# A prologue that projects the unnormalised input and applies the row scale afterwards

## The chip, the cores and the metric

The kernel runs on one core of a Trainium2 chip. The metric is the device time of one execution in microseconds (us), and the median over the runs shown. The engines are TensorE (PE in the rows; PEld is its weight load), VectorE (DVE), ScalarE (ACT), GpSimd (POOL) and SyncE (SP), which here only starts transfers. SBUF is the on-chip working memory of 128 partitions, PSUM the eight banks that TensorE writes.

## The reference

Two blocks over one sequence of 512 tokens and 1024 channels, all in float32. Only the start of the first block matters here:

```
h = rmsnorm(x, norm1_g)            # x * rsqrt(mean(x*x) + 1e-6) * norm1_g, per token
hg_q, hg_f, hg_i, hg_g, ... = split(h @ w_in)
o_hg = hgrn2_scan(silu(hg_q), log(lb + (1 - lb) * sigmoid(hg_f)), hg_i)   # 8 heads of 128
```

Behind it come an mLSTM, a state-space branch, gates, a feed-forward block, and a second block with dilated attention and a short convolution. The norm's factor is one number for each token, so that `(x * rs) @ w` and `(x @ w) * rs` are the same up to rounding.

## The kernel before

Everything is kept transposed: channels on partitions, the 512 tokens along the free axis. A "tile" is a projection onto 128 output channels: eight blocks of 128 input channels, three TensorE instructions for each (`project`, L462, L465, L466), because each float32 operand is split in a rounded high part and the rest: wh x high, wh x rest, wl x high. So one tile is 24 matmuls of 128x512. The weights of tile j come as a "slab" of 512 KB (`raw`, four slots); `wh` is the rounded slab, `wl = raw - wh` overwrites `raw`. From slab 4 on ScalarE makes `wh` (L990) and GpSimd makes `wl` in two halves (L422, `slab_lo`); tile j + 4 can be loaded when tile j has been used.

The program order is written out by hand for each engine, with semaphores between them. The prologue before the change: SyncE loads the input `xs` in four groups of 128 tokens, the slabs 0 to 3 and the transposed input `xT` (needed only late). ScalarE sums the squares of each group (L1000) and makes the token factor (L1004, L1006). VectorE scales the group (`xn`, L1546). TensorE turns it by 24 and then 8 transposes into PSUM banks (L487, L500). ScalarE writes `hh`, the rounded part of the normalised transposed input (L1013); VectorE writes the rest `hl` from PSUM and `hh` (L1553). GpSimd makes the first slabs' `wl`, and `wh` of the slabs 2 and 3 (L432). TensorE also makes the bias row of the second block's attention there (L493). Then come the tiles 0 to 3, the four projections of head 0 of the hgrn2 branch (forget, query, gate, value).

Unit u of that branch works on head u while TensorE projects the four tiles of head u + 1: unit 0 beside tiles 4 to 7, unit 1 beside 8 to 11. Between half tiles TensorE does small pieces of the unit (`hg_half`, `hg_level`, L563); level j needs what `hg_update` (VectorE, L1720, L1726, L1735) and `hg_keep` (ScalarE) have made. Unit 0 on VectorE begins with `hg_pairs` (L1742, L1743). The norm factor is in `hh` and `hl` already, so that the tile results are only copied or clamped out of PSUM (`clamp_f` on VectorE, `copy_turned` and `copy_out` on ScalarE).

Of the kernel before, what the change touches and what calls it, by code (L numbers as in the profile page):

```python
# [65 lines left out]
DN_SHIFT = 16  # L66
O2_PAIRS = ((0, 1), (2, 4), (5, 6), (3, 7))
# [59 lines left out]
def build(nc, slabs, x, xt, par_d, const_d, onehot_d, bias_scratch, out):  # L127
    with ExitStack() as ctx:
        start = -(-nc.sbuf_base // 64) * 64

        def arena(at):
# [33 lines left out]
        hl = sb("hl", [P, KT, T], F32R)  # L165
        area = sb_pos[0]
# [7 lines left out]

        csh = mx("csh", [P, T], F32R)
# [13 lines left out]
        names = """params_in ident_in onr_set masks_in x_in0 x_in1 x_in2 x_in3 onehot_in pre_hi slab_hi slab_split slab_used acc_free0 acc_free1 zero_set  # L189
            pre_h1 xt_in pro_sq pro_rs pro_n pro_tr nrm_rs nrm_h nrm_hi nrm_lo lt_sq lt_add lt_hi lt_lo lt_ss lt_step x2_done lb_step  # L190
            wb_mm wb_ev wb_out wb_in row_step row_act row_mm row_ev row_a row_done rnm_done
            conv_step
            hg_silu hg_e hg_l hg_f hg_k hg_t hg_c hg_tr hg_v hg_kt hg_lv hg_z hg_pd hg_ph hg_pl hg_sl hg_at hg_stp
# [185 lines left out]
        def _(sp):  # L379
# [31 lines left out]
        def _(pool):  # L411
# [13 lines left out]
            pool.wait_ge(S["pro_n"], NB)  # L425
            pool.wait_ge(S["pre_hi"], 1)
            slab_lo(0)
            pool.wait_ge(S["pre_h1"], 1)
            slab_lo(1)
            for j in (2, 3):  # L430
                pool.wait_ge(slab_in[j], 16)
                pool.tensor_tensor(slab(wh, j), slab(raw, j), zero[:, 0:1].broadcast_to([P, KT * P]), ALU.add  # L432
                                   ).then_inc(S["pre_hi"], 1)
                pool.wait_ge(S["pre_hi"], j)
                slab_lo(j)
            with pool.Fori(1, N_SLABS // 4) as it:
# [9 lines left out]
        def _(pe):  # L446
            mm = pe.matmul

            def project(j0, it=None, k=0, src=(hh, hl), n=KT, base=0, t0=None, first=True, last=True,
                        ready=(), order=(), lo=None, late=None):  # L450

                t0 = j0 if t0 is None else t0
                bank, s = acc[t0 % 2], j0 % 4
                pe.wait_ge(S["slab_split"], lin(2 * (j0 + 1), it, 2 * k) if lo is None else lo)
                if first:
                    wait(pe, acc_free[t0 % 2], lin(t0 // 2, it, k // 2))
# [26 lines left out]
            pe.wait_ge(S["ident_in"], 16)  # L483
            for b in range(NB):
                pe.wait_ge(S["pro_n"], b + 1)
                for f in range(6):
                    ins = pe.transpose(blk(psum[2 + f], b), xn[:, b, f * P:(f + 1) * P], ident)  # L487
                    if b == NB - 1:
                        ins.then_inc(S["pro_tr"], 1)
# [6 lines left out]
            def turn_in(f):

                pe.wait_ge(S["nrm_lo"], f - 5)
                for b in range(NB):
                    ins = pe.transpose(blk(psum[2 + f % 6], b), xn[:, b, f * P:(f + 1) * P], ident)  # L500
                ins.then_inc(S["pro_tr"], 1)

            def first(f):

                project(J_HG, order=(f,), first=f == 0, last=f == KT - 1, ready=[(S["nrm_hi"], f + 1)],
                        late=(S["nrm_lo"], f + 1), lo=1 if f < KT // 2 else 2)

            def second(f):

                project(J_HG + 1, order=(f,), first=f == 0, last=f == KT - 1, lo=3 if f < KT // 2 else 4)  # L510

            first(0)
            first(1)
            turn_in(6)
            first(2)
            turn_in(7)
            pe.wait_ge(S["wb_ev"], 2)
            for f in range(3, KT):
                second(f - 3)
                first(f)  # L520
            for f in range(KT - 3, KT):
                second(f)
            for i in range(2, 4):
                project(J_HG + i)
# [1939 lines left out]
```

## Time and profile before

| | |
|---|---|
| median of 3 runs | 1536.94 us (1536.77 to 1536.98) |
| span of the profiled execution | 1535.2 us |
| PE busy | 1521.4 us (99%) |
| DVE, ACT, POOL busy | 807.2, 728.0, 650.1 us |
| granted TensorE clock | 1.00 of full in every stretch |

The span runs from the first to the last instruction of the profiled execution. Its own run time was not recorded beside the span; the shown runs' median is 1.7 us above the span.

### The profile page before, as it was taken

The page shows a single profiled execution, that of the slowest core. Times are in us where ns is not written, and L with a number is a line of the kernel's source. Part 1 is how long each engine was busy: PE and PEld are TensorE (multiplying, and loading weights), DVE is VectorE, ACT ScalarE, POOL GpSimd, SP SyncE. Part 2 cuts the span into 40 slices and gives each one's busy share as a digit, 9 for nine tenths or more (in the row PEclk, how much of TensorE's full clock was granted, in tenths as well). Part 3 has the DMA queues.
Part 4 walks back from the last instruction along what each step waited for, and adds up shares of the span by engine and source line. Part 5 has one row for each costly group of instructions (what it writes and reads, how often), then busy time and mean ns, then how long its engine had stood idle before and what let it go on. Part 6 is the DMA issues. An engine that isn't in the chain of part 4 may idle for free.

```text
span 1535.2 us, 21454 instructions
## 1 busy us (share of the span) xinstructions
PE 1521.4 (99%) x7444; PEld 1254.8 (82%) x7444; DVE 807.2 (53%) x1384; ACT 728.0 (47%) x1162; POOL 650.1 (42%) x497
## 2 busy tenths in 40 slices
PE   7999999999999999999999999999999999999999
PEld 6888888888888888877878888888888887778777
DVE  4677777243466632576642445555542245656771
ACT  6667665323444442365654344444443344445551
POOL 5434333444333354433344444444455544334332
PEclk9999999999999999999999999999999999999999
DMA  6222222233222223222223333333333344222222
GB/s 244 83 70 81 70 69 81 85 96 96 69 76 76 72 95 98 80 83 69 71 81 97 98 96 97 97 98 99 100 96 101 106 134 155 69 83 69 69 70 96
DMA packets 39368, 140.89 MB, mean 92 GB/s; under 512 B 4280, under 2 KB 4792, under 8 KB 39296
## 3 DMA queue, kind: packets, MB, share of 16 engines
q1 hardware_dynamic: 37664, 134.89, 28.0%
q10 hardware_dynamic: 1632, 5.01, 0.8%
q8 instruction: 49, 0.80, 0.2%
q14 instruction: 23, 0.19, 0.0%
HBM read 137.76 MB, written 2.13 MB: 91 GB/s over the span
## 4 chain that ended last, share of the span: by engine, by line
PE 95%; DVE 3%; issue 1%; ACT 0%; DMA 0%; SPq 0%; DVEq 0%
PE bank L462 27%; PE bank L466 27%; PE bank L465 27%; PE bank L947 3%; PE bank L563 1%; PE bank L697 1%; PE bank L865 1%; PE bank L845 1%; PE bank L854 1%; DVE unit L1705 1%; DVE s_p L1971 1%; PE bank L666 0%; PE bank L616 0%; DVE s_e L1961 0%; PE bank L938 0%
## 5 line engine op out<-in xcount | busy, mean ns | idle before, releaser
L422 POOL TENSOR_TENSOR wl<-raw,wh 128x512 fp32r<-128x512 f32 x490 | 646.1, 1341 | 867.6 <-ACT wh L990 855.9
L462 PE MATMUL bank<-hh,wh 128*128 128x512 f32 x904 | 359.5, 398 | 0.0
L466 PE MATMUL bank<-hh,wl 128*128 128x512 f32 x904 | 352.7, 390 | 0.0
L465 PE MATMUL bank<-hl,wh 128*128 128x512 f32 x904 | 352.3, 390 | 0.0
L462 PE MATMUL bank<-yh,wh 128*128 128x512 f32 x800 | 314.7, 393 | 0.4 <-DVE au L2157 0.4
L466 PE MATMUL bank<-yh,wl 128*128 128x512 f32 x800 | 311.7, 390 | 0.0
L465 PE MATMUL bank<-yl,wh 128*128 128x512 f32 x800 | 311.5, 389 | 0.0
L990 ACT ACTIVATE wh<-raw 128x1024 fp32r<-128x1024 f32 x241 | 252.8, 1052 | 112.4 <-DMA raw<-slabs 112.1
L466 PEld LDWEIGHTS bank<-hh,wl 128*128 128x128 f32 x904 | 169.7, 188 | 36.3
L462 PEld LDWEIGHTS bank<-hh,wh 128*128 128x128 f32 x904 | 169.9, 188 | 35.5 <-issue 2.2
L465 PEld LDWEIGHTS bank<-hl,wh 128*128 128x128 f32 x904 | 170.0, 188 | 33.5
L462 PEld LDWEIGHTS bank<-yh,wh 128*128 128x128 f32 x800 | 150.2, 188 | 36.4 <-issue 5.5
L466 PEld LDWEIGHTS bank<-yh,wl 128*128 128x128 f32 x800 | 150.2, 188 | 31.3
L465 PEld LDWEIGHTS bank<-yl,wh 128*128 128x128 f32 x800 | 150.3, 188 | 30.4
L2100 DVE TENSOR_TENSOR f_t<-bank,rsn 128x512 f32<-128x512 f32 x44 | 30.4, 692 | 110.8 <-PE bank L466 108.4
L462 PE MATMUL bank<-fh,wh 128*128 128x512 f32 x176 | 68.5, 389 | 0.0
L465 PE MATMUL bank<-fl,wh 128*128 128x512 f32 x176 | 68.5, 389 | 0.0
L466 PE MATMUL bank<-fh,wl 128*128 128x512 f32 x176 | 68.5, 389 | 0.0
L2063 DVE TENSOR_TENSOR xT<-xT,bank 128x512 f32<-128x512 f32 x16 | 11.0, 688 | 99.0 <-PE bank L466 99.0
L1705 DVE SCALAR_TENSOR_TENSOR unit<-bank,par,unit 128x511 f32<-128x511 f32 (+2 forms) x72 | 53.9, 749 | 2.6
L1414 ACT ACTIVATE f_g<-f_t,par 128x512 f32<-128x512 f32 x22 | 18.0, 817 | 67.5 <-DVE f_t L2100 67.4
L1524 ACT ACTIVATE a_l<-a_l,a_st 128x512 f32<-128x512 f32 x32 | 23.2, 725 | 55.2 <-DVE a_st L2202 55.2
(349 smaller groups left out, 1905.4 us busy)
## 6 DMA issues: line engine op xcount, KB each, us to landing
raw<-slabs SPq DMA_DIRECT2D x245, 512.0 KB, 3.5
wb<-bias_scratch ACTq DMA_DIRECT2D x1, 3584.0 KB, 13.7
xs<-x SPq DMA_DIRECT2D x4, 512.0 KB, 5.7
xT<-xt SPq DMA_DIRECT2D x4, 512.0 KB, 12.2
out<-a_l SPq DMA_DIRECT2D x4, 256.0 KB, 4.6
out<-au SPq DMA_DIRECT2D x3, 256.0 KB, 2.0
con<-consts ACTq DMA_DIRECT2D x1, 767.0 KB, 6.8
oneh<-onehot SPq DMA_DIRECT2D x1, 256.0 KB, 9.3
```

The source lines that it names most:

```text
L422: pool.tensor_tensor(slab(wl, i, half), slab(raw, i, half), slab(wh, i, half).bitcast(F32), ALU.subtract).then_inc(S["slab_split"], 1)
L462: mm(bank[:, :], wh[:, s, b, :], xh, start=first and i == 0, stop=False)
L465: mm(bank[:, :], wh[:, s, b, :], xl, start=False, stop=False)
L466: ins = mm(bank[:, :], wl[:, s, b, :], xh, start=False, stop=last and i == len(order) - 1)
L563: ins = mm(dims((b3, b2)[j % 2], a * P // 2, (P, 2), (1, P // 2)), blk(zk[j % 3], a), dims(zq[j % 4], P * a + h, (2 * P - h, 2), (2 * h, n ...
L697: ins = mm(bank[64 * v:64 * v + 64, o:o + n], s_x[:, b, h + v, :], s_p[v][:, a:a + n], start=k == 0, stop=k == len(parts) - 1)
L947: ins = mm(bank[:, :], w[u][:, n * T + b * P:n * T + (b + 1) * P], v[:, k, :], start=i == 0 and n == 0 and c == 0, stop=i == 3 and n == 1 ...
L990: A(wh[:, i].rearrange("p k f -> p (k f)"), raw[:, i].rearrange("p k f -> p (k f)"), ACT.Copy).then_inc(S["slab_hi"], 1)
L1414: A((f_g, f_v)[v][p][:, :], f_t[v][:, :], ACT.Identity, scale=pc("fcw", lin(3 * NF * v + 3 * p + 2, it, 6)), bias=pc("fcb", lin(p + NF * v ...
L1524: A(a_l[i % 4][:, :], a_l[i % 4][:, :], ACT.Exp, bias=a_st[:, i, 0:1], accum_out=a_st[:, i, 1:2]).then_inc(S["at_ex"], 1)
L1705: ins = STT(dst[:, s:], bank[:, 0:T - s], pc(w, 4 * i + k), dst[:, s:], ALU.mult, ALU.add)
L2100: TT(f_t[v][:, :], acc[j0 % 2][:, :], rsn[:, :], ALU.mult).then_inc(acc_free[j0 % 2], 1)
```

## The change

The normalised copy of the input goes; so do `xs`, `xn`, its squares and all 32 transposes of the prologue. Instead:

- SyncE loads `xT` first, in portions of 1, 2, 2 and 3 blocks of 128 channels, then slabs 2 and 3 and the one-hot table. ScalarE's queue starts the parameters and the slabs 0 and 1 in halves.
- ScalarE writes `yh`, the rounded `x * norm1_g` (`raw_in`), and the squares of `xT`; VectorE writes the rest `yl` (`raw_low`), adds the squares up (`raw_sum`), and makes `wh` of slabs 0 and 1 in halves (`first_hi`). GpSimd makes `wl` of each of these halves as it comes.
- TensorE projects tiles 0 to 7 from `yh`, `yl`. Ahead of the last block of tiles 0 and 1 it sums the squares over the channels by two matmuls with ones; ScalarE makes the token factor `rs1` of them.
- VectorE takes the results of tiles 0 to 7 out of PSUM times `rs1` (`scale_f`, `scale_turned`, `scale_out`).
- During unit 0 GpSimd multiplies `xT` by `rs1` (`hs`, eight instructions), ScalarE rounds that to `hh` (`scale_in`) and VectorE makes `hl` (`scale_rest`), which tile 8 and all later ones read.

The diff, cut to its core:

```diff
+XT_PARTS = ((0, 1), (1, 3), (3, 5), (5, 8))
@@ SyncE
-            for b in range(NB):
-                sp.dma_start(xs[:, b, :], ...).then_inc(S[f"x_in{b}"], 16)
-            for j in range(4):
-                load(j, j, 0)
...
+            for g in range(len(XT_PARTS)):
+                load_xt(g)
+            for j in (2, 3):
+                load(j, j, 0)
@@ GpSimd
-            pool.wait_ge(S["pro_n"], NB)
-            pool.wait_ge(S["pre_hi"], 1)
-            slab_lo(0)
-            pool.wait_ge(S["pre_h1"], 1)
-            slab_lo(1)
+            for half in range(2):
+                for j in range(2):
+                    pool.wait_ge(S["pre_h"], 2 * half + j + 1)
+                    pool.tensor_tensor(slab(wl, j, half), slab(raw, j, half), slab(wh, j, half).bitcast(F32), ALU.subtract
+                                       ).then_inc(S["slab_split"], 1)
...
+            pool.wait_ge(S["raw_rs"], 5)
+            for i in range(4):
+                for f in (2 * i, 2 * i + 1):
+                    pool.tensor_tensor(hs[:, f, :], xT[:, f, :], rs1[:, :], ALU.mult).then_inc(S["nrm_x"], 1)
+                pool.wait_ge(S["slab_hi"], i + 1)
+                slab_lo(i)
@@ TensorE
+            for f in range(KT):
+                first(f)
+                second(f)
+                if f == KT - 2:
+                    pe.wait_ge(S["onr_set"], 1)
+                    pe.wait_ge(S["raw_rs"], 2)
+                    mm(b7[:, :], onr[:, :], dph[:, 0:T], start=True, stop=False)
+                    mm(b7[:, :], onr[:, :], dpl[:, 0:T], start=False, stop=True).then_inc(S["raw_rs"], 1)
+            project(J_HG + 2, src=(yh, yl), to=b6)
+            project(J_HG + 3, src=(yh, yl))
@@ ScalarE
+            for half in range(2):
+                for j in range(2):
+                    load_half(j, half)
...
+                    A(yh[:, f, :], xT[:, f, :], ACT.Identity, scale=pc("norm1", f)).then_inc(S["raw_hi"], 1)
+                    if f >= 4:
+                        act.wait_ge(S["raw_add"], f - 3)
+                    A(zq[1 + f % 3][:, :] if f else dp[:, 0:T], xT[:, f, :], ACT.Square).then_inc(S["raw_sq"], 1)
@@ VectorE
+            def raw_low(f):
+                dve.wait_ge(S["raw_hi"], f + 1)
+                STT(yl[:, f, :], xT[:, f, :], pc("norm1", f), yh[:, f, :].bitcast(F32), ALU.mult, ALU.subtract
+                    ).then_inc(S["raw_lo"], 1)
+            def raw_sum(f):
...
+                TT(dp[:, 0:T], dp[:, 0:T], zq[1 + f % 3][:, :], ALU.add).then_inc(S["raw_add"], 1)
...
+            def scale_rest(i):
+                for f in (2 * i, 2 * i + 1):
+                    dve.wait_ge(S["nrm_hi"], f + 1)
+                    STT(hl[:, f, :], hs[:, f, :], pc("norm1", f), hh[:, f, :].bitcast(F32), ALU.mult, ALU.subtract
+                        ).then_inc(S["nrm_lo"], 1)
```

VectorE at the program's start, before the change (`xn` from `xs`, a whole slab rounded, then the eight rests read from a PSUM bank):

```order
L1546 TENSOR_SCALAR xn<-xs,x_ss 128x1024 x4
L1548 CAST wh<-raw 128x1024
L1553 SCALAR_TENSOR_TENSOR hl<-bank,par,hh 128x512 x8
L1555 TENSOR_TENSOR small<-par 128x8
L1561 TENSOR_SCALAR unit_62<-bank 128x256
L1562 TENSOR_SCALAR unit_62<-bank 128x256
```

And after the change (L1558 is `first_hi`, L1564 `raw_low`, L1572 `raw_sum`; `hgp` is `dp`, the running sum of squares, and `hgq` one of three buffers of squares):

```order
L1564 SCALAR_TENSOR_TENSOR yl<-xT,par,yh 128x512
L1558 CAST wh<-raw 128x512
L1564 SCALAR_TENSOR_TENSOR yl<-xT,par,yh 128x512 x2
L1572 TENSOR_TENSOR hgp<-hgp,hgq_95 128x512
L1564 SCALAR_TENSOR_TENSOR yl<-xT,par,yh 128x512
L1558 CAST wh<-raw 128x512 x2
L1572 TENSOR_TENSOR hgp<-hgp,hgq_96 128x512
L1564 SCALAR_TENSOR_TENSOR yl<-xT,par,yh 128x512
L1572 TENSOR_TENSOR hgp<-hgp,hgq_94 128x512
```

The rests are now made from two operands in SBUF, `xT` and `yh`, and an addition of two SBUF operands stands between them; the pattern goes on to the eighth block.

GpSimd, before (all of it up to the loop over the later slabs):

```order
L422 TENSOR_TENSOR wl<-raw,wh 128x512 x4
L432 TENSOR_TENSOR wh<-raw,pair 128x1024
L422 TENSOR_TENSOR wl<-raw,wh 128x512 x2
L432 TENSOR_TENSOR wh<-raw,pair 128x1024
L422 TENSOR_TENSOR wl<-raw,wh 128x512 x2
```

GpSimd, after:

```order
L430 TENSOR_TENSOR wl<-raw,wh 128x512 x4
L434 TENSOR_TENSOR wh<-raw,pair 128x1024
L424 TENSOR_TENSOR wl<-raw,wh 128x512 x2
L434 TENSOR_TENSOR wh<-raw,pair 128x1024
L424 TENSOR_TENSOR wl<-raw,wh 128x512 x2
L441 TENSOR_TENSOR hs<-xT,rs_81 128x512 x2
L424 TENSOR_TENSOR wl<-raw,wh 128x512 x2
L441 TENSOR_TENSOR hs<-xT,rs_81 128x512 x2
L424 TENSOR_TENSOR wl<-raw,wh 128x512 x2
```

The first ten instructions are the same work in the same order; the eight products `hs` are new and stand among the `wl` of the slabs 4 to 7.

## Rows read from the trace of the kernel before

**Rows 1.** The page: its head, and busy time by engine.

```profile
span 1535.2 us, 21454 instructions
PE 1521.4 (99%) x7444; PEld 1254.8 (82%) x7444; DVE 807.2 (53%) x1384; ACT 728.0 (47%) x1162; POOL 650.1 (42%) x497
```

**Rows 2.** All that PE waited for from 0 to 130 us.

```profile
PE bank L487 <- DVE xn L1546: 9.0, 1, 9.0
```

**Rows 3.** Timeline of PE: start us, length us, line, operation.

```profile
9.02 5.23 PE L487 MATMUL bank<-con,xn 128*128 128x128 f32 x24 [9.02 <-DVE xn L1546]
14.18 1.03 PE L493 MATMUL bank<-oneh,par 64*8 64x512 f32 x4
15.14 0.50 PE L462 MATMUL bank<-hh,wh 128*128 128x512 f32 x1
...
16.63 0.60 PE L500 MATMUL bank<-con,xn 128*128 128x128 f32 x4
...
43.39 0.62 PE L563 MATMUL bank<-hgq,hgk 128*128 128x128 f32 x4
```

**Rows 4.** The chain that ended last: start us, us, count.

```profile
1521.52 4.11 PE bank L947 x18
```

**Rows 5.** Stretches: us; busy of PE, PEld, DVE, ACT, POOL; granted clock, DMA, GB/s.

```profile
9.00:15.14 6.14, 6.12 (x29) 4.97 (x29) 3.56 (x6) 4.29 (x10) 2.87 (x3) 1.00 1.03 380
37.94:64.88 26.94, 26.94 (x139) 22.92 (x138) 16.98 (x42) 17.41 (x33) 10.12 (x8) 1.00 0.25 79
64.88:91.80 26.92, 26.92 (x143) 22.99 (x143) 21.14 (x53) 18.19 (x37) 11.01 (x8) 1.00 0.26 79
```

**Rows 6.** ACT's start, and three of its 128x512 instructions.

```profile
0.76 0.41 ACTq L993 DMA_DIRECT2D con<-consts  x1
1.68 1.28 ACT L984 ACT_TABLE_LOAD   x1 [1.68 <-PEq L2457]
4.75 1.06 ACT L1000 ACTIVATE xq<-xs 128x1024 f32<-128x1024 f32 x1 [1.79 <-DMA xs<-x]
...
26.75 0.63 ACT L1106 ACTIVATE hg<-hg 128x512 f32<-128x512 f32 x1
27.41 0.63 ACT L1108 ACTIVATE hg<-hg 128x512 f32<-128x512 f32 x1
```

**Rows 7.** POOL's timeline.

```profile
17.64 1.89 POOL L432 TENSOR_TENSOR wh<-raw,pair 128x1024 fp32r<-128x1024 f32 x1
19.60 2.54 POOL L422 TENSOR_TENSOR wl<-raw,wh 128x512 fp32r<-128x512 f32 x2
34.33 6.10 POOL L422 TENSOR_TENSOR wl<-raw,wh 128x512 fp32r<-128x512 f32 x4 [1.66 <-ACT wh L990]
1327.44 2.98 POOL L422 TENSOR_TENSOR wl<-raw,wh 128x512 fp32r<-128x512 f32 x2 [5.60 <-ACT wh L990]
```

**Rows 8.** DVE's timeline beside it.

```profile
12.12 0.69 DVE L1548 CAST wh<-raw 128x1024 fp32r<-128x1024 f32 x1
17.23 3.38 DVE L1553 SCALAR_TENSOR_TENSOR hl<-bank,par,hh 128x512 fp32r<-128x512 f32 x5 [0.94 <-ACT hh L1013]
34.28 0.69 DVE L1742 TENSOR_TENSOR hgp<-unit,hg 128x512 f32<-128x512 f32 x1
34.88 1.52 DVE L1743 TENSOR_TENSOR hgp<-hgq,hg 128x256 f32<-128x256 f32 x1
36.32 1.52 DVE L1720 TENSOR_TENSOR hgq<-hgq,hg 128x256 f32<-128x256 f32 x1
40.84 0.43 DVE L1720 TENSOR_TENSOR hgq<-hgq,hg 128x256 f32<-128x256 f32 x1
65.88 0.91 DVE L1742 TENSOR_TENSOR hgp<-unit,hg 128x512 f32<-128x512 f32 x1
1327.62 1.66 DVE L2241 SCALAR_TENSOR_TENSOR c<-c,par,c 128x511 f32<-128x511 f32 x1
1329.31 1.66 DVE L2244 SCALAR_TENSOR_TENSOR c<-c,par,c 128x511 f32<-128x511 f32 x1
```

More of the change, by code:

```diff
@@ L480, in late_sums, with first, second @@
                     sum_all((b6, b7)[q], lt_h[q][:, :], lt_l[q][:, :], S["lt_ss"])
[L483 to L489, printed above, removed]
+            def first(f):
+                project(J_HG, src=(yh, yl), order=(f,), first=f == 0, last=f == KT - 1, ready=[(S["raw_hi"], f + 1)],
+                        late=(S["raw_lo"], f + 1), lo=1 if f < KT // 2 else 3)
+            def second(f):
+                project(J_HG + 1, src=(yh, yl), order=(f,), first=f == 0, last=f == KT - 1, lo=2 if f < KT // 2 else 4)
+            for f in range(KT):
[8 more added lines that the diff above has]
+            project(J_HG + 3, src=(yh, yl))
             pe.wait_ge(S["params_in"], 16)
@@ L492, in _ @@
             for c in range(2):
-                mm(acc[1][32 * c:32 * c + AT_HEADS, :], par[0:64, PAR["rel"]:PAR["rel"] + AT_HEADS],
+                mm(b5[32 * c:32 * c + AT_HEADS, :], par[0:64, PAR["rel"]:PAR["rel"] + AT_HEADS],
                    oneh[0:64, c * T:(c + 1) * T], start=True, stop=True).then_inc(S["wb_mm"], 1)
[L496 to L524, printed above, removed]
+            pe.wait_ge(S["ident_in"], 16)
             pe.wait_ge(S["masks_in"], 16)
-            pe.wait_ge(S["onr_set"], 1)
-            pe.wait_ge(S["kbr_set"], 1)
+            pe.wait_ge(S["onr_set"], 2)
             def sum_all(bank, h, l, sem):
@@ L733, in hg_tile @@
                 j0 = J_HG + 4 * (p if it is not None else u)
+                scaled = it is not None or u > 0
+                src = (hh, hl) if scaled else (yh, yl)
                 if part == 0:
-                    project(j, it, 8)
+                    project(j, it, 8, src=src, ready=[(S["nrm_lo"], b + 1) for b in range(KT)] if it is None and u == 1 else ())
                 else:
-                    project(j, it, 8, order=range(4), last=False)
+                    project(j, it, 8, src=src, order=range(4), last=False)
                     hg_half(2 * part, u, p, j0, it)
-                    project(j, it, 8, order=range(4, 8), first=False)
+                    project(j, it, 8, src=src, order=range(4, 8), first=False)
                 hg_half(2 * part + 1, u, p, j0, it)
@@ L1603, in _ @@
             hg_forget(0)
+            scale_out(J_HG + HG_G, unit[0][:, HG_G, :], b6)
             hg_first(0, unit[0])
@@ L1847, in hg_part @@
                     hg_states(u)
+                if not scaled:
+                    scale_rest(part)
             def hg_pair(it):
```

202 lines of the change are left out of this document (120 added, 82 removed).

## The prediction

> **What bounds the kernel now.** I read the page first: PE is busy for 1521.4 of 1535.2 us [rows 1]. Then what PE waits for in the first 130 us: one wait, 9.0 us, for VectorE's `xn` [rows 2]. So the time is the moment at which PE starts, plus its stream, plus whatever gap a change opens in it; every microsecond by which PE comes later to a fixed place near the start is a microsecond of the total. I take two such places. Tile 4 starts when tiles 0 to 3 are done: L563 at 43.39 comes right behind the 24 matmuls of tile 4 [rows 3]; a matmul of 128x512 is 4.11 / 18 = 0.228 us [rows 4], a tile 5.45, hence 37.94. Unit 0 then lasts to 64.88, where tile 8 starts, with PE busy all of its 26.94 us [rows 5].
>
> Then the engines beside PE. The stretch 37.94 to 64.88 has VectorE at 16.98 us, so 9.96 us of slack; the next unit has 26.92 - 21.14 = 5.8 [rows 5]. The change gives VectorE and GpSimd work just there and ahead of it, so what matters is how these two get along.
>
> **The row that decides.** GpSimd alone makes half a slab of `wl` in 1.27 us (2.54 for two), a whole `wh` in 1.89 [rows 7]. From 34.33 it has four halves in a row and needs 6.10 us, not 5.08. In this time VectorE runs four 256-element operations with both inputs in SBUF: they start at 34.88, 36.32 and so on, 1.44 apart, each shown as 1.52; the same L1720 takes 0.43 at 40.84, when GpSimd has stopped [rows 7, 8]. So each waits for the other's instruction and they take turns, one for one. The form that the change uses (scalar_tensor_tensor, 512 elements, two SBUF inputs) does it too: L2241 and L2244 take 1.66 each, start 1.69 apart, beside two halves that take 2.98 together [rows 7, 8]. But L1553, which reads a PSUM bank and one SBUF operand, runs five in 3.38 us (0.66 apart) from 17.23, while GpSimd works throughout [rows 7, 8]. Before, the prologue's rests were of this free kind. After, `raw_low` reads `xT` and `yh`, and `raw_sum` adds SBUF to SBUF: both are of the other kind.
>
> The Trainium skill, "SBUF — State Buffer", section "Who interferes with whom", says that a VectorE instruction with two SBUF inputs and a GpSimd one that reads SBUF exclude each other, and that issue order decides who blocks. It names no turns. The rows show turns; if instead the engine that issues back to back kept the port, the time would be that of rival B.
>
> **The prologue, step by step.** Removed: the wait of 9.0 us and 32 transposes, 5.16 us + 0.88 on PE. PE's start now hangs on the first half slab. ScalarE's queue issues six transfers at some 0.46 us before its table load (two of them ended at 1.68 before [rows 6]), so its first `yh` starts at about 1.68 + 4 x 0.46 + 1.28 = 4.8. The first 512 KB of input were there at 4.75 [rows 6]; at the 380 GB/s of the stretch from 9 us [rows 5] the first half slab, behind parameters and input, lands at about 5.7 (4.8 to 6.5), the second at 7.6, all four halves by 12. `wl` of the first half comes at 7.9, and PE starts there instead of 9.02.
>
> From 5.7 on one resource, the port that VectorE and GpSimd share, is booked nearly without a gap until the squares are summed. VectorE: four half casts of 0.35 (half of L1548), eight `raw_low` of 0.66, seven `raw_sum` of 0.60 (L1742 to L1743), `onr` and `dpl` 0.75: 11.6 us [rows 8]. GpSimd: 8 x 1.27 + 2 x 1.89 = 13.9 us [rows 7]. An alternating pair is 0.17 shorter than its parts (1.27 + 0.34 against 1.44), ten times: -1.7. ScalarE's rounding of the sum stands between the last two, 0.63 and a signal: 0.8 [rows 6]. Total 24.6, so the last operand of the sum, `dpl`, is ready at 30.3 to 30.9; take 30.7. By turns, `raw_low` of the blocks 4 to 7 comes at about 16.4, 20.7, 24.9 and 28.5, and PE, which needs 1.4 us for a block of both tiles, waits for each. ScalarE's sixteen instructions take 0.63 at most each, ten us in all, and are hidden.
>
> At 30.8 PE still has to do: 2 sums, 6 matmuls of block 7, 48 of tiles 2 and 3 (56 x 0.228 = 12.8), the bias rows 0.96 (L493, moved behind them, [rows 3]). It has stood for about four us. The transposes that follow the first long idle are 5.16 / 24 = 0.215 apart, those of L500 0.11 [rows 3]: half rate for some 5 us, although the granted clock reads 1.00 [rows 5]. No row shows a second such idle, so the cost is between 0 and 2.5 us; I take 2.5, the only case seen. The skill, "TensorE: Matmul & The Clock Gate", section "What's actually happening", has the array return to 1.2 GHz when it has idled; by that rule it is 2.5, without it 0.
>
> So 30.8 + 12.8 + 0.96 + 2.5 = 47.1. Ahead of tile 4 PE also waits for `kbr`, which VectorE rounds behind `scale_out` of the gate tile (done about 41), L1601, two copies and four turns of GpSimd (two `hs`, two halves of slab 5): about 48.3. Tile 4 starts at 48.3, not 37.94: **+10.4 us**. If only PE counted from here, the whole would end 10.4 later.
>
> **Unit 0.** VectorE comes to `hg_pairs` (L1742) at about 49.6, before at 34.28 [rows 8]: 15.3 later. Up to the same instruction of unit 1 (65.88) it gets more work: eight `scale_rest` of 0.66, the results of three tiles and one clamp, 0.7 + 0.7 + 0.6 + 0.35, together 7.6 us; and some two us more of turns with `hs` 4 to 7. It has 9.96 us of slack to pay with. So it is 15.3 + 7.6 + 2.0 - 10.0 = 14.9 late in unit 1, at 80.8. Before it was there 1.0 us after PE had started tile 8, and level 1 of unit 1 was ready hardly before PE asked for it; so PE is pushed to this lateness, **+4.3** on top of 10.4. Tile 8's own wait for `hl` is hidden: its first six blocks take 4.1 us and only the last pair comes from the end of unit 0. Unit 1 has 5.8 us of slack, so nothing more is added, and nothing behind it changes: PE's stream is full to the end and gives nothing back. GpSimd's ten us of `hs` are paid for in these terms; otherwise it has 26.9 - 10.1 us free per unit [rows 5]. The loads of slabs 4 to 7 follow PE as before.
>
> Sum: +14.7 on the profiled span, 1549.9; the median stands 1.7 above the span, so **1551.6 us**. Bounds: no half rate -2.5, no wait for `kbr` -1.3, unit 0 absorbed -4.3; and up by 6 if ScalarE's answers between VectorE's steps (its `hg_keep` waits) lengthen unit 0. This case alone: 1543.5 to 1558.
>
> **The rivals.** A, the change does what it says: the port hardly matters. Then `wl` of the first half comes at 7.4, PE loses 2.5 us at half rate, the 48 matmuls of tiles 0 and 1 and the sum end at 7.4 + 11.4 + 2.5 = 21.3, tiles 2 and 3 at 32.2, the bias rows at 33.2: -4.8 against 37.94. In unit 0 7.6 us go into 9.96 of slack; with a late start of VectorE I put +1. Time 1533. For it: PE's only wait is removed, and transfers start earlier. Against: the four pairs at 34.88 and the two at 1327.62. It decides from where VectorE is blocked by less than about 5 of the 13.9 us of GpSimd. Even so the gain is small, because the bias rows and the sum stay on PE. Chance 0.17.
>
> B, VectorE keeps the port while its queue is full, and GpSimd starves. The sum is ready near 19; but the halves of slab 3, last in the port's 24 us, come at 30, so tile 3 runs 30 to 35.5, the bias rows to 36.4 (-1.5), and unit 0 costs +4.3: 1539.7. Against: not one of the turns seen went so. Chance 0.10.
>
> C, as forecast, but beyond 1558: unit 0 stalls at each level. Chance 0.06. The forecast keeps 0.67.
>
> **The numbers.** 0.2% is 3.1 us, about what a measurement of this kernel can tell from no change. Faster (under 1533.9): most of A, 0.12. Same: the rest of A and a little of B, 0.08. Slower: 0.80. The range for 8 in 10 goes from A's 1533 to 1559.
>
> **What would show it.** After: `raw_low` and `raw_sum` shown at 1.7 to 1.9 us beside GpSimd and 0.7 beside none; the two sum matmuls at about 31 us with a wait of four us ahead; PE's waits in the first 50 us no longer one but many, for `yl`; tile 4 near 48 and tile 8 near 79; stretches behind unit 1 as before. I am wrong if the 15 two-input operations run at 0.7 us while GpSimd is busy, if the sums stand before 22 us, or if unit 0 shows PE without waits. A half rate shows as matmuls 0.46 apart behind the wait.

## The result, and the profile after

| | before | after |
|---|---|---|
| median (lowest to highest) | 1536.86 us (1536.54 to 1536.98), 4 runs | 1555.99 us (1554.58 to 1556.73), 4 runs |
| profiled execution: own time, span | not recorded, 1535.2 us | 1556.73, 1554.9 us |
| ratio | | 1.0122, 95% interval 1.0108 to 1.0137 |

The change makes the kernel 19.1 us slower; the prediction said 14.7, with a range that holds the result. The page of the kernel after, its head, busy time, and granted clock of TensorE in 40 slices:

```profile
span 1554.9 us, 21428 instructions
PE 1524.5 (98%) x7414; PEld 1253.2 (81%) x7414; DVE 837.9 (54%) x1411; ACT 729.8 (47%) x1158; POOL 666.4 (43%) x505
...
PEclk8999999999999999999999999999999999999999
```

PE is busy for 3.1 us more than in [rows 1], in 30 instructions fewer; the span is 19.7 us longer. So most of the loss is waiting (16.6 us more than before by the next table), and PE's busy time grows where the clock is lower (first digit). All that PE waited for from 0 to 130 us (us in total, times, longest), where [rows 2] has one line:

```profile
PE bank L470 <- POOL wl L430: 10.3, 2, 9.8
PE bank L506 <- DVE hgpl L1589: 4.8, 1, 4.8
PE bank L473 <- DVE yl L1564: 4.6, 2, 2.3
PE bank L470 <- DVE unit L1606: 3.9, 1, 3.9
PE bank L470 <- issue: 1.0, 1, 1.0
PE bank L588 <- DVE hg L1789: 0.7, 1, 0.7
PE bank L553 <- issue: 0.3, 1, 0.3
```

The first line is the start. The second is the sum of the squares, the third `raw_low`, the fifth `kbr`: all three were in the prediction. (The view names no releaser for the fifth, "issue"; VectorE's cast `kbr` ends at 49.32, PE goes on at 49.54, and in copies_first, where the cast is early, the line is gone.) The fourth was not: it is the PSUM bank that tile 5 wants, and that VectorE has not yet emptied of the value tile (`scale_turned`). VectorE's timeline:

```profile
7.57 0.43 DVE L1558 CAST wh<-raw 128x512 fp32r<-128x512 f32 x1 [7.57 <-DMA raw<-slabs]
...
14.28 1.78 DVE L1572 TENSOR_TENSOR hgp<-hgp,hgq 128x512 f32<-128x512 f32 x1
15.98 1.78 DVE L1564 SCALAR_TENSOR_TENSOR yl<-xT,par,yh 128x512 fp32r<-128x512 f32 x1
17.68 2.38 DVE L1572 TENSOR_TENSOR hgp<-hgp,hgq 128x512 f32<-128x512 f32 x1
...
29.01 0.68 DVE L1572 TENSOR_TENSOR hgp<-hgp,hgq 128x512 f32<-128x512 f32 x1
...
31.18 0.69 DVE L1589 TENSOR_TENSOR hgpl<-hgp,hgph 128x512 fp32r<-128x512 f32 x1 [0.69 <-ACT hgph L1011]
...
50.44 0.68 DVE L1805 TENSOR_TENSOR hgp<-unit,hg 128x512 f32<-128x512 f32 x1
...
51.71 1.51 DVE L1789 TENSOR_TENSOR hg<-hg,hg 128x256 f32<-128x256 f32 x1
...
58.70 0.41 DVE L1603 TENSOR_TENSOR unit<-bank,rs 128x256 f32<-128x256 f32 x1
```

GpSimd's beside it:

```profile
14.10 3.11 POOL L430 TENSOR_TENSOR wl<-raw,wh 128x512 fp32r<-128x512 f32 x2 [2.23 <-DVE wh L1558]
17.17 2.34 POOL L434 TENSOR_TENSOR wh<-raw,pair 128x1024 fp32r<-128x1024 f32 x1
...
25.26 3.28 POOL L424 TENSOR_TENSOR wl<-raw,wh 128x512 fp32r<-128x512 f32 x2
```

While GpSimd works, each operation of VectorE with two SBUF inputs of 512 elements is shown at 1.75 to 1.78 us and the next starts 1.67 to 1.70 after it, or 2.38 and 2.30 beside GpSimd's rounding of a whole slab (L434). At 28.5 GpSimd stops, and the next L1572 takes 0.68. That answers to the turns of [rows 7, 8]. Three stretches (us; busy of PE, PEld, DVE, ACT, POOL; granted clock, DMA, GB/s):

```profile
32.00:37.30 5.30, 5.28 (x13) 4.14 (x14) 2.61 (x7) 2.35 (x5) 2.71 (x2) 0.50 0.29 76
...
49.54:84.01 34.47, 29.90 (x138) 24.85 (x139) 29.97 (x58) 20.89 (x37) 15.03 (x11) 0.90 0.17 58
84.01:110.90 26.89, 26.57 (x141) 22.45 (x140) 23.47 (x57) 18.34 (x37) 11.53 (x8) 1.00 0.26 79
```

Their bounds are places of PE's timeline:

```profile
9.84 0.80 PE L470 MATMUL bank<-yh,wh 128*128 128x512 f32 x1 [9.84 <-POOL wl L430]
10.43 0.63 PE L473 MATMUL bank<-yl,wh 128*128 128x512 f32 x1
10.86 0.63 PE L474 MATMUL bank<-yh,wl 128*128 128x512 f32 x1
...
32.02 0.77 PE L506 MATMUL bank<-hgph,onr 128*128 128x512 f32 x1 [4.80 <-DVE hgpl L1589]
...
33.01 0.63 PE L470 MATMUL bank<-yh,wh 128*128 128x512 f32 x1
33.43 0.63 PE L473 MATMUL bank<-yl,wh 128*128 128x512 f32 x1
...
49.54 0.47 PE L470 MATMUL bank<-yh,wh 128*128 128x512 f32 x1 [1.05 <-issue]
...
59.59 0.76 PE L470 MATMUL bank<-yh,wh 128*128 128x512 f32 x1 [3.86 <-DVE unit L1606]
...
83.77 0.48 PE L470 MATMUL bank<-hh,wh 128*128 128x512 f32 x1
...
89.82 0.69 PE L553 MATMUL bank<-hgq,hgk 128*128 128x128 f32 x4 [0.32 <-issue]
```

Tile 4 starts at 49.54 (before 37.94: +11.6), tile 8 at 84.01 (before 64.88: +19.1). (These are the ends of the small matmuls that stand just ahead of the tile; its own first matmul starts at 83.77, before at 64.63.) Unit 0 thus takes 34.5 us for work that took 26.9 [rows 5]. Unit 1 is not free either: from the first matmul of tile 8 to that of tile 12 it takes 29.38 us (83.77 to 113.15), before 28.83 (64.63 to 93.46), so 0.55 more, around the wait at 89.82. In 1423 us behind it, taken at an offset of 19 us, PE is busy for 1420.1 of them, before for 1419.4: nothing more is lost there. Of the span's 19.7 us, 11.6 lie ahead of tile 4, 7.5 in unit 0 and 0.55 in unit 1.

### The profile page after: what moved, and what is told of

Read it like the earlier page. It is cut to its first block, busy times and chain, and to the rows that moved or that the text cites. A ratio compares the mean times of both kernels' runs of the same rounds, so it can differ in the third digit from the quotient of the medians.

```text
span 1554.9 us, 21428 instructions
## 1 busy us (share of the span) xinstructions
PE 1524.5 (98%) x7414; PEld 1253.2 (81%) x7414; DVE 837.9 (54%) x1411; ACT 729.8 (47%) x1158; POOL 666.4 (43%) x505
## 4 chain that ended last, share of the span: by engine, by line
PE 91%; DVE 3%; issue 1%; ACT 0%; DVEq 0%
PE bank L470 26%; PE bank L474 25%; PE bank L473 25%; PE bank L939 2%; PE bank L553 1%; PE bank L687 1%; PE bank L857 1%; PE bank L837 1%; PE bank L846 1%; DVE unit L1768 1%; DVE s_p L2045 1%; PE bank L656 0%; PE bank L606 0%; DVE s_e L2035 0%; PE bank L930 0%
## 5 line engine op out<-in xcount | busy, mean ns | idle before, releaser
L470 PE MATMUL bank<-yh,wh 128*128 128x512 f32 x864 | 343.1, 397 | 15.6 <-POOL wl L430 10.3
L473 PE MATMUL bank<-yl,wh 128*128 128x512 f32 x864 | 338.9, 392 | 4.6 <-DVE yl L1564 4.6
L474 PE MATMUL bank<-yh,wl 128*128 128x512 f32 x864 | 338.7, 392 | 0.0
L470 PE MATMUL bank<-hh,wh 128*128 128x512 f32 x840 | 333.6, 397 | 0.0
L474 PE MATMUL bank<-hh,wl 128*128 128x512 f32 x840 | 327.5, 390 | 0.0
L473 PE MATMUL bank<-hl,wh 128*128 128x512 f32 x840 | 327.2, 390 | 0.0
L470 PEld LDWEIGHTS bank<-yh,wh 128*128 128x128 f32 x864 | 163.7, 189 | 56.1 <-POOL wl L430 11.0
L473 PEld LDWEIGHTS bank<-yl,wh 128*128 128x128 f32 x864 | 163.8, 190 | 38.7 <-DVE yl L1564 5.8
L474 PEld LDWEIGHTS bank<-yh,wl 128*128 128x128 f32 x864 | 163.5, 189 | 34.5
L470 PEld LDWEIGHTS bank<-hh,wh 128*128 128x128 f32 x840 | 157.8, 188 | 32.4 <-issue 1.4
```

The costliest lines, as they stand in the source:

```text
L470: mm(bank[:, :], wh[:, s, b, :], xh, start=first and i == 0, stop=False)
L473: mm(bank[:, :], wh[:, s, b, :], xl, start=False, stop=False)
L474: ins = mm(bank[:, :], wl[:, s, b, :], xh, start=False, stop=last and i == len(order) - 1)
```

## The experiments

Each is an edit of the kernel after. Two places tell most: when tile 4 starts, and when the wait for tile 5's bank ends (59.59 in the kernel after).

### Are they turns at the port?

**act_wh**: ScalarE, behind its squares 5 and 6, rounds slabs 2 and 3 instead of GpSimd.

```diff
@@ GpSimd
             for j in (2, 3):
-                pool.wait_ge(slab_in[j], 16)
-                pool.tensor_tensor(slab(wh, j), slab(raw, j), zero..., ALU.add).then_inc(S["pre_hi"], 1)
@@ ScalarE
+                    if f in (5, 6):
+                        act.wait_ge(slab_in[f - 3], 16)
+                        A(wh[:, f - 3]..., raw[:, f - 3]..., ACT.Copy).then_inc(S["pre_hi"], 1)
```

> ScalarE, which waits for VectorE most of the time between 14 and 30 us, rounds slabs 2 and 3 (1.05 us each) instead of GpSimd (two instructions shown as 2.34). If the port that VectorE and GpSimd share sets the prologue, 2 x 1.89 = 3.8 us leave the booked stretch: dpl ready at 28.0 instead of 31.8, tile 4 at 45.7 instead of 49.5, total 1552.2. If the order of the transfers or PE's own work set it, nothing changes: 1556.

Measured: 1553.47 us (1552.12 to 1553.93), before 1537.16; ratio 1.0104 (1.0087 to 1.0121). The sum stands at 28.27 instead of 32.02 and the bias rows at 42.56 instead of 47.46: 3.7 us won at the sum for two instructions that GpSimd alone makes in 1.89 each [rows 7], 3.8 in all. The 3.7 is not exact: the first half slab landed at 6.89 here and at 7.57 in the kernel after, from the same start, and in three other runs with the prologue unchanged up to the sum (value_first, copies_first, no_hs) the sum stands at 31.37 to 31.70. So the gain is 3.1 to 3.7 us. At tile 5's bank only 2.9 of it are left (56.68).

**no_sums**: VectorE's seven additions of the squares are left out, so the token factor comes from one block of channels alone. ScalarE, too, no longer waits for them.

```diff
                 dve.wait_ge(S["raw_sq"], f + 1)
-                if f > 1:
-                    dve.wait_ge(S["raw_add"], f - 1)
-                TT(dp[:, 0:T], dp[:, 0:T], zq[1 + f % 3][:, :], ALU.add).then_inc(S["raw_add"], 1)
```

> The seven additions of squares are left out (the token factor is then made from one block of channels only, so this part of the computation is missing); ScalarE no longer waits for them. If the turns with GpSimd are what costs, each addition gives back its own 0.60 us and its place in the queue: the sum matmuls come at about 24 instead of 32 us, total 1548. If only VectorE's own operation time counted, 7 x 0.60 = 4.2 us: 1551.8. If the weights set the pace of tiles 0 and 1, 1556.

Measured: 1549.44 us (1547.65 to 1550.68); ratio 1.0077 (1.006 to 1.0094). The sum stands at 24.94, 7.1 us earlier. Seven additions of 0.6 are 4.2 of it. For the rest, `dpl` now runs ahead of GpSimd's last halves, which end at 27.2; in the kernel after they end at 28.5 and `dpl` starts 2.6 behind that. ScalarE's missing waits may have a part in it; this run does not separate them. The four last `raw_low` are now beside GpSimd without a pause:

```profile
14.81 6.45 DVE L1564 SCALAR_TENSOR_TENSOR yl<-xT,par,yh 128x512 fp32r<-128x512 f32 x4
```

That is 1.6 us each, where the engine alone needs 0.75. The total lies between the 1548 of the turns and the 1551.8 of the operations' own time.

**dve_lo**: as act_wh, and VectorE also makes `wl` of slabs 0 to 3, so that GpSimd has nothing to do until 26 us. VectorE gets eight two-input instructions more.

```diff
@@ GpSimd
-            for half in range(2):
-                for j in range(2):
-                    ...
-            for j in (2, 3):
-                ...
-                slab_lo(j)
@@ VectorE, behind each first_hi, and for slabs 2 and 3 behind dpl
+                TT(wl[:, j, k]..., raw[:, j, k]..., wh[:, j, k]..., ALU.subtract).then_inc(S["slab_split"], 1)
```

> On top of act_wh (1553.47) VectorE itself makes wl of the slabs 0 to 3: eight instructions of 0.60 us more on VectorE, eight of 1.27 us less on GpSimd, which then does nothing before 33 us. If the shared port is what is booked, 10.2 us of it go and 4.8 come, and no turns are left: dpl ready at about 23 instead of 28, total 1549.5. If VectorE's own work is the bound, it is 4.8 us more: 1558.

Measured: 1548.68 us (1548.55 to 1549.79); ratio 1.0079 (1.0062 to 1.0095). VectorE does more and the kernel is 4.8 us faster than act_wh and 7.3 faster than the kernel after. VectorE's timeline there:

```profile
15.67 0.75 DVE L1565 SCALAR_TENSOR_TENSOR yl<-xT,par,yh 128x512 fp32r<-128x512 f32 x1
16.33 0.69 DVE L1573 TENSOR_TENSOR hgp<-hgp,hgq 128x512 f32<-128x512 f32 x1
16.93 0.75 DVE L1565 SCALAR_TENSOR_TENSOR yl<-xT,par,yh 128x512 fp32r<-128x512 f32 x1
...
23.55 2.49 DVE L1559 TENSOR_TENSOR wl<-raw,wh 128x512 fp32r<-128x512 f32 x4
```

The sum stands at 23.78, tile 4 starts at 41.29. In rival A's world, in which the two engines do not disturb each other, eight more instructions on VectorE would not have brought the sum 4.5 us forward (28.27 in act_wh). PE's earlier start, 8.37 instead of 9.15, explains less than one us of it. This settles the mechanism of the prologue.

### Does the half rate cost anything?

**warm1**: 20 more matmuls of 128x512 into a bank that nobody reads fill PE's wait for the sum (they add work, nothing is left out).

```diff
                 if f == KT - 2:
+                    for i in range(20):
+                        mm(b4[:, :], wh[:, 0, 0, :], yh[:, 0, :], start=True, stop=True)
                     pe.wait_ge(S["onr_set"], 1)
```

> Twenty matmuls into an unused bank fill PE's wait of 4.8 us for the sum of squares, so that PE does not stand; nothing else changes, and nothing is computed with them. The 13 matmuls from 32.0 to 37.3 us ran at half rate (granted clock 0.50). If that half rate costs the end, tiles 2 and 3, and VectorE's steps behind the gate tile, come 2.6 us earlier: 1553.4. If VectorE's chain in unit 0 sets the end whatever PE's rate is, 1556.

Measured: 1556.87 us (1556.79 to 1558.08); ratio 1.0132 (1.0115 to 1.0149). That answers to the second of the two numbers, not to 1553.4. The granted clock of the stretch behind the sum is now full:

```profile
32.00:37.30 5.30, 5.30 (x25) 4.37 (x24) 2.10 (x5) 1.80 (x4) 2.14 (x2) 1.00 0.31 80
```

The bias rows move from 47.46 to 45.95 although the sum is 1.1 us later. Yet the gain is gone in unit 0:

```profile
60.81 0.77 PE L470 MATMUL bank<-yh,wh 128*128 128x512 f32 x1 [5.02 <-DVE unit L1608]
61.37 0.63 PE L473 MATMUL bank<-yl,wh 128*128 128x512 f32 x1
```

PE waits longer for the same bank, which VectorE frees. VectorE itself came to `hg_pairs` 0.9 us earlier (49.50), but seven of its next operations then fell beside GpSimd instead of five (the table below), and the bank was free 1.2 us later. So in this kernel full rate behind the sum gave nothing at the end. It does not show that the half rate would cost nothing where VectorE isn't the later of the two.

### What is in unit 0?

**value_first**: the value tile is taken out of PSUM ahead of `hg_pairs` instead of behind the second update.

```diff
                 if part == 0:
+                    if it is None and u < 2:
+                        scale_turned(J_HG + 4 * u + HG_I, U[:, HG_I, :], None)
                     hg_pairs(u, U)
...
-                    if it is None and u < 2:
-                        scale_turned(J_HG + 4 * u + HG_I, U[:, HG_I, :], None)
```

> In unit 0 VectorE takes the value tile out of its bank ahead of hg_pairs and the updates, not behind them. PE waited 3.86 us at 55.7 for this bank and then ran at half rate for 5 us. If the bank alone were the cost, both vanish: 1555.99 - 3.9 - 2.4 = 1549.7. If VectorE, full with turns, is the bound in unit 0, the next thing it is late with is hgpl, ready at 60.6 (now 61.3 with 0.7 us put ahead): the sum matmuls L566 stand at 61.5 instead of 64.8, total 1552.7.

Measured: 1556.46 us (1556.02 to 1557.01); ratio 1.0128 (1.0111 to 1.0144). No gain, against both numbers that I had written down (1549.7 and 1552.7). The bank's wait is gone, but another takes its place on PE, and two rows of VectorE show why:

```profile
65.66 0.68 PE L553 MATMUL bank<-hgq,hgk 128*128 128x128 f32 x4 [2.39 <-ACT hgk L1081]
```

```profile
58.60 3.49 DVE L1624 SCALAR_TENSOR_TENSOR hl<-hs,par,hh 128x512 fp32r<-128x512 f32 x2
62.02 0.41 DVE L1603 TENSOR_TENSOR unit<-bank,rs 128x256 f32<-128x256 f32 x1
```

The L1603 at 62.02 was at 61.96 in the kernel after. The order within VectorE's queue changes which wait PE shows, not when VectorE is through.

**no_hs**: GpSimd's eight products `hs` are left out; ScalarE and VectorE take `xT` in their place, so the input of the later tiles lacks the token factor. The waits for the products go with them.

```diff
-                for f in (2 * i, 2 * i + 1):
-                    pool.tensor_tensor(hs[:, f, :], xT[:, f, :], rs1[:, :], ALU.mult).then_inc(S["nrm_x"], 1)
@@ ScalarE (VectorE's scale_rest likewise)
-                    act.wait_ge(S["nrm_x"], f + 1)
-                    A(hh[:, f, :], hs[:, f, :], ACT.Identity, scale=pc("norm1", f)).then_inc(S["nrm_hi"], 1)
+                    A(hh[:, f, :], xT[:, f, :], ACT.Identity, scale=pc("norm1", f)).then_inc(S["nrm_hi"], 1)
```

> GpSimd's eight products hs are left out (hh and hl are made from xT unscaled, so that all tiles from 8 on are projected from the input without the token factor); VectorE's and ScalarE's instructions keep their number and size. If turns with GpSimd cost in unit 0, VectorE is there about 4 to 6 us earlier, PE's wait for the bank and the half rate behind it go, and kbr is there in time: total 1547 to 1549. If it is VectorE's added 7.6 us alone, less than 2 us: 1554 or more.

Measured: 1551.86 us (1551.17 to 1552.27); ratio 1.0095 (1.0078 to 1.0112). It gains 4.1 us, less than expected. The sum stands nearly as before (31.70), so the gain comes behind it: tile 4 starts at 48.42 instead of 49.54, without a wait for `kbr`, and the wait for the bank is 0.9. What it might have gained beyond is held up elsewhere: VectorE is through early, but has to wait for ScalarE, which stands in `bias_rows` until PE has made the bias rows:

```profile
52.13 0.97 DVE L1780 TENSOR_TENSOR hgq<-hgq,hg 128x256 f32<-128x256 f32 x1 [4.09 <-ACT hg L1087]
```

**copies_first**: the two copies, `kbr` and `gg` stand ahead of `scale_out` of the gate tile, where VectorE was idle for 3.3 us.

```diff
             hg_forget(0)
-            scale_out(J_HG + HG_G, unit[0][:, HG_G, :], b6)
-            hg_first(0, unit[0])
             for i in range(2):
...
             TT(gg[:, :], par[...], par[...], ALU.mult)
+            scale_out(J_HG + HG_G, unit[0][:, HG_G, :], b6)
+            hg_first(0, unit[0])
```

> VectorE idles from 38.9 to 42.1 for the gate tile; the two copies, kbr and gg (shown as 2.93, 1.17 and 1.26 us beside GpSimd later on) move there. Only kbr counts: tile 4 starts at 48.5, 1555.0. VectorE's chain is the bound in unit 0: hg_pairs starts about 5 us earlier, of which ScalarE's wait for the bias rows (until 50.4) takes some; PE's wait of 3.86 us at 55.7 and the half rate behind it shrink: 1552.

Measured: 1554.28 us (1553.74 to 1554.7); ratio 1.0111 (1.0094 to 1.0128). `kbr`'s wait is gone and `hg_pairs` starts 5.9 us earlier (44.59 instead of 50.44), but the bank is free only 2.7 us earlier.

**bias_early**: PE makes the bias rows in its wait for the sum, and ScalarE takes them out in its own.

```diff
@@ PE, ahead of the sum (removed behind tile 3)
+                    for c in range(2):
+                        mm(b5[...], par[0:64, ...], oneh[0:64, ...], ...).then_inc(S["wb_mm"], 1)
@@ ScalarE, behind the squares (removed behind the gate of unit 0)
+                bias_rows()
```

> The bias rows (0.96 us of PE) move into PE's wait of 4.8 us for the sum of squares, and ScalarE's copies of them into its wait ahead of 30.5. If PE's own work were the bound, 1.0 us less: 1555. If VectorE's chain is the bound (kbr ready at 49.3, hgpl at 60.6), tile 4 still starts at 49.5 and the total stays at 1556; it may even rise, as ScalarE is free to round slab 6 at 47 and GpSimd then meets VectorE's copies.

Measured: 1557.53 us (1555.58 to 1558.7); ratio 1.0133 (1.0116 to 1.015). Nothing gained, but the run is no clean test: ScalarE's copies of the bias rows and the transfer that it starts behind them now stand ahead of its rounding of the sum, which begins at 31.48 instead of 30.52. So the sum is at 32.98, tile 4 waits 1.9 us for `kbr`, and the bank is free at 59.72.

**weights_first**: SyncE's queue starts the slabs 0 and 1 in halves too, between the portions of the input; ScalarE's starts only parameters and constants.

```diff
@@ SyncE
-            for g in range(len(XT_PARTS)):
-                load_xt(g)
+            load_xt(0)
+            load_half(0, 0)
+            load_half(1, 0)
+            load_xt(1)
+            load_xt(2)
+            load_half(0, 1)
+            load_half(1, 1)
+            load_xt(3)
@@ ScalarE
-            for half in range(2):
-                for j in range(2):
-                    load_half(j, half)
```

> Only the queues' order changes: SyncE's queue starts portion 0 of the input, both first half slabs, two portions, the two second halves, the last portion; ScalarE's queue keeps the parameters and the constants. The first half slab landed at 7.57, PE began at 9.84. If what is booked from that landing on is one chain (the port), the total falls by as much as the landing comes earlier: about 1.5 us, 1554.5. If the late transfers are hidden behind something else, 1556 and no change.

Measured: 1553.65 us (1553.06 to 1556.23); ratio 1.0106 (1.009 to 1.0123). The first half slab lands at 6.02 instead of 7.57 (6.75 to 7.42 in the eight other runs that start it as the kernel after does) and PE starts at 8.28 instead of 9.84. The sum follows 1.4 us earlier (0.7 against copies_first and value_first), and PE waits 6.5 us for it instead of 4.8. The profiled span is only 0.5 shorter (1554.4), the median 2.3; the runs spread by 3.2, so the size of this gain is not settled.

Put side by side, the runs that keep the order of unit 0 show one pattern. The second column is when `hg_pairs` starts on VectorE, the third how many of its eight operations with two SBUF inputs, from there to the bank, are shown at 1.2 us or more, the fourth when PE's wait for the bank ends (it waited 2.0 to 5.0 us in each of them), the last the span less the fourth:

```
kernel          hg_pairs   long   bank     span     span - bank
after             50.44      5    59.59   1554.9      1495.3
act_wh            45.36      7    56.68   1552.1      1495.4
weights_first     47.84      7    59.16   1554.4      1495.2
bias_early        51.42      4    59.72   1554.7      1495.0
copies_first      44.59      8    56.93   1552.7      1495.8
warm1             49.50      7    60.81   1555.0      1494.2
dve_lo            42.18      5    51.33   1546.8      1495.5
no_sums           41.97      7    53.29   1548.9      1495.6
```

The span follows the bank, from 51.33 to 60.81, within 0.8 us either way. The time from `hg_pairs` to the bank is not constant: 8.3 us in bias_early, 12.3 in copies_first, for the same instructions. It goes by how many of them fall beside GpSimd's `hs` and `wl`: 8.3 us with four long ones, 9.2 with five, 11.3 with seven, 12.3 with eight, about 1.0 us for each. That is why an earlier start is paid back in part, or, in warm1, more than paid back.

### Can all of it be had together?

**comb1**: act_wh, value_first, copies_first, bias_early and weights_first together, and PE's sum in the middle of tile 2 instead of ahead of the last block of tiles 0 and 1:

```diff
-            project(J_HG + 2, src=(yh, yl), to=b6)
+            project(J_HG + 2, src=(yh, yl), to=b6, order=range(4), last=False)
+            pe.wait_ge(S["onr_set"], 1)
+            pe.wait_ge(S["raw_rs"], 2)
+            mm(b7[:, :], onr[:, :], dph[:, 0:T], start=True, stop=False)
+            mm(b7[:, :], onr[:, :], dpl[:, 0:T], start=False, stop=True).then_inc(S["raw_rs"], 1)
+            project(J_HG + 2, src=(yh, yl), to=b6, order=range(4, 8), first=False)
```

> All together: ScalarE rounds slabs 2 and 3, transfers as in weights_first, bias rows early, copies early, value tile first, and PE's sum of squares in the middle of tile 2 and no longer ahead of block 7. By the port's account the chain starts 1.5 earlier and is 3.8 shorter, PE no longer stands for the sum, tile 4 starts at about 40 and unit 0 costs some 4: 1543. If the pieces only hide one another, the sum is no better than the best of them, 1552.

Measured: 1550.61 us (1550.42 to 1550.77); ratio 1.0088 (1.0071 to 1.0105). Tile 3 starts at 32.76, so tile 4 at about 38.2, hardly later than the 37.94 of the kernel before. The prologue is repaired, and the kernel is still 13.7 us slower. Nearly all of that lies in unit 0 (tile 8's first matmul is at 76.97, 12.3 later than before), whose waits are for ScalarE's `hgk` (5.0 in two, with half rate behind the first), VectorE's `hg` (1.3), a tile's bank (0.6) and `hgpl` (0.8). Some 1.2 us are lost in unit 1, with a wait for `hg` of 1.0. VectorE and GpSimd there:

```profile
44.03 1.48 DVE L1788 TENSOR_TENSOR hgq<-hgq,hg 128x256 f32<-128x256 f32 x1
45.44 1.48 DVE L1794 TENSOR_TENSOR hg<-hg,hg 128x256 f32<-128x256 f32 x1
46.84 1.50 DVE L1803 TENSOR_TENSOR hg<-hg 128x256 f32<-128x256 f32 x1
```

```profile
43.79 2.85 POOL L450 TENSOR_TENSOR hs<-xT,rs 128x512 f32<-128x512 f32 x2
46.60 2.88 POOL L436 TENSOR_TENSOR wl<-raw,wh 128x512 fp32r<-128x512 f32 x2
```

**comb_no_hs**: comb1 with no_hs's edits, so again without the token factor in the later tiles' input.

> comb1 (1550.61, tile 4 at 38.2 as in the kernel before, so that all of its loss is in unit 0) without GpSimd's eight products (hh and hl are made from the input without the token factor; that part of the computation is missing). If turns with these products are the cost of unit 0, VectorE ends its first part 5 us or more earlier and PE's waits of 3.3 and 1.6 us go: 1542 to 1544. If VectorE's added 7.6 us and the chain between VectorE and ScalarE are, 1549.

Measured: 1545.06 us (1544.95 to 1545.24); ratio 1.0052 (1.0036 to 1.0069). It gains 5.6 us on comb1: the turns with `hs`, and whatever ScalarE and VectorE waited for the products themselves. The updates that took 1.5 us each take 0.41 there:

```profile
44.87 0.41 DVE L1791 TENSOR_TENSOR hg<-hg,hg 128x256 f32<-128x256 f32 x1
45.20 0.41 DVE L1800 TENSOR_TENSOR hg<-hg 128x256 f32<-128x256 f32 x1
```

The other 8.1 us stay: tile 8's first matmul is at 71.57, 6.9 later than before, and the rest is lost in unit 1. The waits are for `hgk` (3.5), `hg` (1.4, and 1.0 in unit 1) and banks (1.3 with the prologue's).

**comb_dve_late**: comb1 with dve_lo's edits, and with `hs` moved behind `hg_pl`, between the slabs 7, 8 and 9, so that it does not meet the first updates of unit 0. ScalarE's and VectorE's work on the products (`scale_in`, `scale_rest`) moves back with it.

```diff
@@ GpSimd
+            for i in range(8):
                 pool.wait_ge(S["slab_hi"], i + 1)
+                slab_lo(i % 4)
+                if 3 <= i < 6:
+                    pool.wait_ge(S["hg_pl"], 1)
+                    for f in {3: (0, 1), 4: (2, 3), 5: (4, 5, 6, 7)}[i]:
+                        pool.tensor_tensor(hs[:, f, :], xT[:, f, :], rs1[:, :], ALU.mult).then_inc(S["nrm_x"], 1)
```

> The best whole version that the account points to: comb1, with wl of the slabs 0 to 3 by VectorE, and the eight products only once hg_pl of unit 0 is made, behind slabs 7, 8 and 9, with scale_in and scale_rest moved to the parts 1, 2 and 3. Prologue: four to five us less than in comb1 (tile 4 at about 34.5). Unit 0: four turns fewer in part 0, and the same number of two-input operations, +7 on PE's own 26.9. By the port's account 1541; if the place of the products doesn't matter, 1546. The kernel before has 1536.9; I do not expect it to be beaten, as VectorE's added 7.6 us stay.

Measured: 1551.9 us (1551.74 to 1552.01); ratio 1.0097 (1.008 to 1.0114). Both numbers written down, 1541 and 1546, were wrong. Two places went otherwise:

```profile
25.40 0.80 PE L473 MATMUL bank<-yh,wh 128*128 128x512 f32 x1 [2.92 <-DVE wl L1566]
...
72.25 0.55 PE L592 MATMUL bank<-con,hg 128*128 128x128 f32 x3 [4.11 <-DVE hg L1801]
```

Tile 2 waited for `wl`, which VectorE makes behind `dpl`, so tile 3 started at 33.87, 1.1 later than in comb1; and the turns with `hs` came at the later levels, where PE then waited 4.1 us. They were moved, not removed.

No version beats the kernel before. The best complete one is dve_lo at 1548.68 us.

## Why the prediction was right, and where it missed

**The row that decides: right.** VectorE's operations with two SBUF inputs and GpSimd's instructions take turns one for one, at 1.70 and 2.30 a pair where 1.44 (256 elements) and 1.69 had been seen [rows 8]. dve_lo, act_wh and no_sums show the cause, not only the pattern. The Trainium skill, "SBUF — State Buffer", section "Who interferes with whom", says that a VectorE instruction with two SBUF inputs and a GpSimd one that reads SBUF exclude each other; the traces agree. Rival B's world, in which VectorE keeps the port, does not occur. "`raw_low` of the blocks 4 to 7 comes at about 16.4, 20.7, 24.9 and 28.5": they end at 17.8, 21.7, 25.7 and 29.1. PE waited for two of them, 2.3 us each, and not for each of the four.

**The prologue: right in kind, each step about one us late.** "The first half slab, behind parameters and input, lands at about 5.7 (4.8 to 6.5)" was mis-sized: it landed at 7.57, and not before 6.75 in any run with the same start. By then 1.88 MB had been moved (248 GB/s over these 7.57 us), so the half slab did not have the transfer engines to itself and what stood ahead of it. What held it longest is open; with later portions of the input started behind the halves it landed at 6.02 (weights_first). The four starts on ScalarE's queue took 2.42 us together, 0.6 each and not 0.46, so the first `yh` began at 5.49 instead of 4.8. PE started at 9.84 instead of 7.9. PE's own late start cost nothing, as PE then waited for the sum anyway, but the late landing moved the booked stretch: `dpl` was ready at 31.9 against 30.7, the wait was 4.8 us against "about four". The half rate came (granted clock 0.50, which is 1.2 GHz, for 5.3 us), `kbr`'s wait measured 1.05 us against 1.3. Tile 4 started at 49.54 against 48.3: +11.6 instead of +10.4.

**Unit 0: the term that was mis-sized.** The +4.3 "on top of 10.4" measured +7.5 up to tile 8 and 0.55 more in unit 1. (The 4.3 is also a slip by its own sum: 14.9 less 10.4 is 4.5.) Two things were wrong in it. First, the way: I let PE meet VectorE's lateness in unit 1 alone. VectorE did come to `hg_pairs` of unit 1 at 87.56, 21.7 us later than before and not 14.9, but that held PE up by only the 0.55. PE met the lateness sooner, at tile 5's bank: the value tile leaves PSUM behind two updates that stand in turns with `hs` and `wl`. Second, what stands in it: behind that wait of 3.9 us PE ran at half rate again. I had put the half rate in the first gap and none in a second; it cost 2.5 us here (12 matmuls from 59.59 to 64.81, which is 5.2 us, against 12 x 0.228). The waits of unit 0 (3.9 and 0.7) and this 2.5 make 7.1 of the 7.5. The sum of VectorE's work was short, too: it is busy for 29.97 us in the stretch of unit 0, 13.0 more than in [rows 5], where I had 7.6 and 2.0. That the range held the result thus owes something to luck: the amount of unit 0 was reasoned along a way that PE hardly felt, and the 6 us upwards were put there for ScalarE's answers, not for this bank. warm1 warns against adding such pieces up, though: there the first gap's half rate is gone, and the end does not move. As the table shows, the span goes with the moment at which VectorE frees that bank.

**"Unit 1 has 5.8 us of slack, so nothing more is added": nearly right.** It adds 0.55 us, and the stream behind it is as before.

**What stays open.** Of the 13.7 us by which comb1 is slower, some 12.3 lie in unit 0 and 1.2 in unit 1. 5.6 go with `hs`. The rest, 8.1, I put down to VectorE's added work there (7.6 us by the prediction's sum) and to its chain with ScalarE, whose `hg_keep` waits for VectorE's updates and is waited for by them. That is only argued: no run takes one of the two away. A version that takes the factor into `hh` on an engine that isn't in this chain was not tried.

## What to carry to other kernels

Ask of each operation on VectorE where its inputs lie. An operation that reads PSUM and one SBUF operand ran beside GpSimd at its own pace (0.66 apart [rows 8]); the same arithmetic on two SBUF operands started 1.0 to 1.7 us later each time, as it waited for one GpSimd instruction. And where a chain through a second engine sets the end, a gap closed on the first (warm1, value_first) gave nothing; find the one place at which they meet, and see whether the span moves with it.

## What the hardware did that I had not expected

- The granted clock fell to 0.50 and 0.51 (1.2 of 2.4 GHz) behind waits of 4.8 and 3.9 us, and matmuls of 128x512 were then shown at 0.63 us and 0.43 apart. Behind the waits of 2.3 us at 21.78 and 25.78 in the kernel after they stayed at 0.23 to 0.24 apart. The length of the last wait alone doesn't tell: in bias_early the wait of 2.34 us before 25.28 and the one of 2.02 before 59.72 were followed by 0.43 apart and a granted clock of 0.50.
- In the kernel before transposes ran at half rate with the granted clock shown at 1.00 [rows 3, 5]. In the kernel after, too, the first matmuls (10.43 to 13.37, behind 9.84 us without work) stand 0.43 apart while the column reads 1.00; behind the later waits half rate and the column agree.
- Operations that read one SBUF operand and write SBUF, too, were long beside GpSimd: the `kbr` cast of 128x128 took 1.17 us at 48.15, where the `onr` cast of the same shape took 0.21 at 29.61, after GpSimd had stopped.
